# Reordering the chunks of a gated projection stage, and the splits, transposes and table load around it

### What does this kernel compute?

```python
for l in range(2):
    ...                                             # mixer, added to h
    hm = rms_norm(h, g_mlp[l])
    h = h + jnp.square(jax.nn.relu(hm @ w_mlp_in[l])) @ w_mlp_out[l]     # 1024 -> 4096 -> 1024
    gate = jax.nn.sigmoid(rms_norm(h, g_ple[l]) @ w_ple_gate[l])         # 1024 -> 1024
    h = h + gate * (p[l] @ w_ple_proj[l])                                # 256 -> 1024
```

### Which lines change?

In the gated stage the projection's chunk moves from the last place to the third, between the second and the third gate chunk, in the weight stream as well. ScalarE copies the projection's result out of `tb` into `p_out`, and VectorE multiplies from there. The transposes of the lower half for the next stage now stand ahead of the last tile of the last gate chunk, and the transposes of the second half stand earlier in the first gate chunk. The wait for the whole of `h` ahead of the next stage's first transposes is gone. ScalarE loads the table for the sigmoid by an instruction of its own ahead of the first wait for a gate tile. In the MLP one low split that stood at the start of the gated stage is done at the end of the MLP; for that each low split of the loop moves one place ahead, so that the order in a turn is split, hidden layer, split as before, with every index of a split one higher.

```diff
@@ -237,7 +237,8 @@
             for _ in columns_by_steps(pe, *args, **kw):
                 pass
 
-        def rows(pe, c, dst, src, kts, n, start, stop, i=0, view=None, acc_done=None, after=None, before_last=None):
+        def rows(pe, c, dst, src, kts, n, start, stop, i=0, view=None, acc_done=None, after=None, before_last=None,
+                 before_at=None):
 
 
             pe.wait_ge(lo_done, c + 1 + RAW * i)
@@ -250,7 +251,7 @@
             for t, nn, kt in order:
                 a_hi = src(kt)[:, 0, t * P:(t + 1) * P]
                 a_lo = src(kt)[:, 1, t * P:(t + 1) * P]
-                if before_last is not None and (t, nn, kt) == (TT - 1, n - 1, 0):
+                if before_last is not None and (t, nn, kt) == (before_at or (TT - 1, n - 1, 0)):
                     before_last()
                 if after is not None and (t, nn) == (0, 0):
                     after(kt)
@@ -304,8 +305,6 @@
             if last_kind in (None, "bridge"):
                 for t in range(TT):
                     flip(pe, n, t, 0)
-            if last_kind == "ple":
-                h_ready(pe, n, 1, 1)
             flip(pe, n, 0, 1)
             if n == 0:
                 flip(pe, n, 1, 1)
@@ -515,11 +514,12 @@
                                   ALU.subtract).then_inc(hid_lo, 1)
 
             hidden(0, 0)
+            split_lo(dve, c, SPLIT)
             with dve.Fori(0, (PAIRS_A - 1) // 3) as i:
                 for j in range(3):
-                    split_lo(dve, c, 2 * j + SPLIT, i)
+                    split_lo(dve, c, 1 + 2 * j + SPLIT, i)
                     hidden(j + 1, 1 + 2 * j, i)
-                    split_lo(dve, c, 1 + 2 * j + SPLIT, i)
+                    split_lo(dve, c, 2 + 2 * j + SPLIT, i)
             residual(dve, n, c + CHUNKS_MLP - 1, row_scale)
 
 
@@ -655,26 +655,51 @@
 
 
 
+        GATE = (0, 1, 3, 4)
+        PROJ = 2
+
         def ple_pe(pe, l, c, n):
-            for j in range(4):
+
+            for j in range(2):
                 pe.wait_ge(*when("x_lo", (n, j)))
-                rows(pe, c + j, acc_tn, lambda kt: xT[:, 2 * j + kt, :, :], 2, 2, j == 0, j == 3,
-                     view=wide, acc_done=("gate", c) if j == 3 else None,
-                     before_last=(lambda: flip(pe, n, 1, 1)) if j == 0 else None)
+                gate_rows(pe, c, n, j)
             pe.wait_ge(*when("p_lo", l))
-            rows(pe, c + 4, lambda t, nn: tb[:, 2 * nn + t, :], lambda kt: cat[:, 6 + kt, :, :], 2, 2, True, True, view=wide,
-                 acc_done=c + 4, before_last=flip_lower(pe, n))
+            pe.wait_ge(*when("x_lo", (n, 3)))
+            rows(pe, c + PROJ, lambda t, nn: tb[:, 2 * nn + t, :], lambda kt: cat[:, 6 + kt, :, :], 2, 2, True, True, view=wide)
+            for j in range(2, 4):
+                gate_rows(pe, c, n, j)
+
+        def gate_rows(pe, c, n, j):
+            before = (lambda: flip(pe, n, 1, 1)) if j == 0 else None
+            if j == 3:
+                lower = flip_lower(pe, n)
+
+                def before():
+                    pe.wait_ge(*when("proj", (c, 1, 1)))
+                    if lower is not None:
+                        lower()
+            rows(pe, c + GATE[j], acc_tn, lambda kt: xT[:, 2 * j + kt, :, :], 2, 2, j == 0, j == 3,
+                 view=wide, acc_done=("gate", c) if j == 3 else None, before_last=before, before_at=(0, 1, 0) if j == 0 else None)
+
+        p_out = cut(5120, TT, D)
 
         def ple_act(act, l, c, n):
             act.wait_ge(*when("p_in", l))
             act.activation(cat[:, 6:8, 0, :], p_in, ACT.Copy).then_inc(*sig("p_hi", l))
-            for j in range(4):
+            for j in range(3):
                 split_hi(act, c, j + SPLIT)
+            used(act, c + PROJ)
+            for nn in range(2):
+                for t in range(TT):
+                    act.activation(p_out[:, t, nn * 512:(nn + 1) * 512], tb[:, 2 * nn + t, :], ACT.Copy)\
+                       .then_inc(*sig("proj", (c, t, nn)))
+            split_hi(act, c, 3 + SPLIT)
             act.wait_ge(*when("rstd", n))
+            act.preload_act_table_set("sigmoid_and_others")
             for nn in range(2):
                 for t in range(TT):
                     if (t, nn) == (1, 1):
-                        used(act, c + 3)
+                        used(act, c + GATE[3])
                     else:
                         act.wait_ge(*when("acc_done", (("gate", c), t, nn)))
                     act.activation(xn[:, t, nn * 512:(nn + 1) * 512], acc[:, 2 * t + nn, :], ACT.Sigmoid,
@@ -690,12 +715,11 @@
                     if (t, nn) == (1, 1):
                         if n + 1 != BRIDGE:
                             x_low(dve, n + 1, 0)
-                        used(dve, c + 4)
-                    else:
-                        dve.wait_ge(*when("acc_done", (c + 4, t, nn)))
+                    dve.wait_ge(*when("proj", (c, t, nn)))
                     dve.wait_ge(*when("gate", (l, t, nn)))
-                    g, hv = xn[:, t, nn * 512:(nn + 1) * 512], h[:, t, nn * 512:(nn + 1) * 512]
-                    dve.tensor_tensor(g, tb[:, 2 * nn + t, :], g, ALU.mult).then_inc(*sig("own", ("ple", l, t, nn)))
+                    part = slice(nn * 512, (nn + 1) * 512)
+                    g, hv = xn[:, t, part], h[:, t, part]
+                    dve.tensor_tensor(g, p_out[:, t, part], g, ALU.mult).then_inc(*sig("own", ("ple", l, t, nn)))
                     dve.wait_ge(*when("own", ("ple", l, t, nn)))
                     dve.tensor_tensor(hv, hv, g, ALU.add).then_inc(*sig("h_new", (n + 1, t, nn)))
 
@@ -1853,7 +1877,7 @@
                     dve.tensor_copy(bfc[:, 1, :], cst[:, C_CAUSNEG:C_CAUSNEG + P])
                     dve.tensor_copy(bfc[:, 2, :], cst[:, C_STRNEG:C_STRNEG + P]).then_inc(*sig("masks", 0))
                 else:
-                    if last_kind not in ("bridge", "ffn"):
+                    if last_kind not in ("bridge", "ffn", "mlp"):
                         split_lo(dve, c, -2 + SPLIT)
                     if kind not in ("bridge", "mlp"):
                         split_lo(dve, c, -1 + SPLIT)
@@ -1947,8 +1971,8 @@
         w_out = row_chunks(a["w_out"][l])
         out.extend(w_out[2:] + w_out[:2])
         woven([column_chunks(a["w_mlp_in"][l])], row_chunks(a["w_mlp_out"][l]))
-        out.extend(row_chunks(a["w_ple_gate"][l]))
-        out.extend(row_chunks(a["w_ple_proj"][l]))
+        w_gate = row_chunks(a["w_ple_gate"][l])
+        out.extend(w_gate[:2] + row_chunks(a["w_ple_proj"][l]) + w_gate[2:])
 
     def swiglu(f, i):
         gu = a[f + "_w_gate_up_2"][i]
```

### Where does the old version spend its time?

How to read it: one execution, slowest core, us unless ns; L and a number is a source line. 1 busy time by engine, 2 the same in 40 slices (tenths; PEclk the granted TensorE clock), 3 DMA queues, 4 the chain that set the end, 5 groups by cost and what they waited for, 6 DMA issues and landing times.

```text
span 2783.6 us, 38348 instructions
## 1 busy us (share of the span) xinstructions
PE 2654.8 (95%) x14970; PEld 2271.9 (82%) x14970; DVE 1745.5 (63%) x1901; ACT 1342.4 (48%) x1554; POOL 6.8 (0%) x17
## 2 busy tenths in 40 slices
PE   7899998999899999999999999999789999999998
PEld 7688786887788988888887888887668888888887
DVE  6666676666666656666666666666536666666665
ACT  5444454444544545454444544544435454454543
POOL 0000000000000000000000000000000000000000
PEclk9899997999999999999999999999879999999999
DMA  7255442554455335555533455554305555543452
GB/s 281 76 184 182 174 167 76 184 182 173 158 187 194 139 106 201 191 176 189 194 139 119 168 195 181 182 191 156 114 31 197 182 180 187 190 162 124 170 184 73
DMA packets 63479, 454.95 MB, mean 163 GB/s; under 512 B 7104, under 2 KB 7360, under 8 KB 8848
## 3 DMA queue, kind: packets, MB, share of 16 engines
q1 hardware_dynamic: 61920, 448.82, 45.3%
q0 software_dynamic: 1024, 3.51, 0.4%
q10 hardware_dynamic: 432, 1.13, 0.1%
HBM read 452.38 MB, written 1.05 MB: 163 GB/s over the span
## 4 chain that ended last, share of the span: by engine, by line
PE 86%; DVE 6%; ACT 5%; issue 2%; DMA 1%; SPq 0%; DVEq 0%; ACTq 0%
PE tb L450 23%; PE tb L448 13%; PE acc L258 9%; PE acc L260 9%; PE acc L259 9%; PE tb L447 3%; ACT w_hi L200 2%; DVE w_lo L207 2%; PE acc L227 2%; PE acc L229 1%; PE acc L230 1%; PE tb L289 1%; PE acc L771 1%; PE acc L773 1%; PE acc L772 1%
## 5 line engine op out<-in xcount | busy, mean ns | idle before, releaser
L207 DVE TENSOR_TENSOR w_lo<-raw,w_hi 128x2048 fp32r<-128x2048 f32 x426 | 975.1, 2291 | 376.6 <-ACT w_hi L200 375.7
L200 ACT ACTIVATE w_hi<-raw 128x2048 fp32r<-128x2048 f32 x426 | 814.3, 1912 | 368.2 <-PE acc L260 303.8
L450 PE MATMUL tb<-xT,w_hi 128*128 128x512 f32 x2772 | 988.3, 396 | 0.0
L448 PE MATMUL tb<-xT,w_lo 128*128 128x256 f32 x3168 | 819.1, 279 | 0.0
L448 PEld LDWEIGHTS tb<-xT,w_lo 128*128 128x128 f32 x3168 | 597.2, 189 | 33.8
L450 PEld LDWEIGHTS tb<-xT,w_hi 128*128 128x128 f32 x2772 | 521.2, 188 | 106.7
L258 PE MATMUL acc<-w_hi,cat 128*128 128x512 f32 x1024 | 403.1, 394 | 6.7 <-issue 3.5
L260 PE MATMUL acc<-w_lo,cat 128*128 128x512 f32 x1024 | 400.0, 391 | 0.0
L259 PE MATMUL acc<-w_hi,cat 128*128 128x512 f32 x1024 | 399.9, 391 | 0.0
L258 PEld LDWEIGHTS acc<-w_hi,cat 128*128 128x128 f32 x1024 | 193.0, 189 | 46.7 <-issue 4.0
L260 PEld LDWEIGHTS acc<-w_lo,cat 128*128 128x128 f32 x1024 | 192.8, 188 | 40.8
(11 more groups left out here) (309 smaller groups left out, 3340.4 us busy)
## 6 DMA issues: line engine op xcount, KB each, us to landing
raw<-in_stream SPq DMA_DIRECT2D x426, 1024.0 KB, 4.8
h<-in_x SPq DMA_DIRECT2D x2, 512.0 KB, 5.1
gain<-in_gains POOLq DMA_DIRECT2D x2, 512.0 KB, 9.3
xn<-in_gates POOLq DMA_DIRECT2D x2, 512.0 KB, 8.7
out<-xn SPq DMA_DIRECT2D x2, 512.0 KB, 2.7
cst<-in_consts ACTq DMA_DIRECT2D x1, 960.5 KB, 12.5
big<-in_pT POOLq DMA_DIRECT2D x2, 256.0 KB, 3.0
gain<-in_gains POOLq DMA_DIRECT2D x1, 320.0 KB, 3.8
```

What stands on the lines that cost most here:

```text
L200: act.activation(w_hi[:, k % SPLIT, :], raw[:, k % RAW, :], ACT.Copy).then_inc(hi_done, 1)
L207: dve.tensor_tensor(w_lo[:, k % SPLIT, :], raw[:, k % RAW, :], w_hi[:, k % SPLIT, :], ALU.subtract).then_inc(lo_done, 1)
L448: last = pe.matmul(banks[f][:, 0:SEQ], lo, xT[:, kt, 0, :], start=False, stop=False)
L450: last = pe.matmul(banks[f], hi, both, start=False, stop=kt == KT - 1)
```

### What were the times without the change?

| | |
|---|---|
| time, median of 3 runs | 2787.2 us (2786.41 to 2787.54) |
| the profiled execution's own time | 2785.38 us |
| its span | 2783.6 us |
| mean granted clock of TensorE | 0.975 |
| TensorE busy with matmuls | 2654.8 us, 95% of the span |
| VectorE busy | 1745.5 us, 63% |
| ScalarE busy | 1342.4 us, 48% |
| the chain that ended last: PE, DVE, ACT, issue | 86%, 6%, 5%, 2% |

### What was predicted before the run?

TensorE was taken to bound the stretches that change. Plus 7.8 us for the MLP turns, minus about 0.8, made plus 7.0 us: 2794.2 us, 0.25% slower, range 2789.5 to 2797.5.

### Did it help?

Change in run time: +0.36%.

The changed kernel takes 2798.59 us (median of 7 runs, 2793.47 to 2802.78), beside 2787.88 us (7 runs, 2786.41 to 2793.72) for the kernel before on the same chips. The ratio is 1.0036, with a 95% interval of 1.0024 to 1.0047: slower by 0.24% to 0.47%, some 6.7 to 13.1 us. The profiled execution has a span of 2794.5 us at a mean granted clock of 0.974, 10.9 us more than before.

The account below looks back on a forecast made before the run.

Parts of the forecast that it names:

- the MLP loop loses time: MLP loop: VectorE's low split delays the hidden layer's addition, so TensorE starts the next "up" late; plus 7.8 us.
- a turn's loss: MLP loop: each turn loses about 0.28 us, in fourteen turns of each of two MLPs, 28 in all.
- release and restart: MLP turn, between the addition's end and TensorE's next "up": some 0.2 us, estimated from overlaps of the profile's rows.
- The MLP's end: After the last turn: hidden layer 4.0 us later, last "down" 2.4 us late; with another split, 2.9 of 3.30 us eaten.
- the split ahead of the residual: End of the MLP: another VectorE split ahead of the residual adds about 0.5 us.
- The gated stage's end: Earlier table load and copy help, last sigmoid and next high halves wait: first stage gains about nothing, second about 0.5 us.

### Why was the prediction right in its cause and wrong in its size?

The main cause of the slowdown is the new order of VectorE's work in the MLP loop: the addition that empties the bank for the next "up" chunk stands behind a low split of 2.29 us. TensorE then waits in each of 28 turns, which take 11.36 us instead of 10.99, 10.4 us together. With the splits' old order put back and the rest of the change kept the kernel took 2780.0 us, against 2798.59 with all of it and 2787.88 before; with only the addition moved ahead of the split it took 2784.9 us and its turns 10.99.

- **That the MLP loop loses time was forecast and holds.** The forecast placed the addition's end 5.54 us after the start of the "down" chunk; the turn at 276 us of the trace after shows 281.27 - 275.74 = 5.53. In the kernel before, TensorE started the next "up" 5.44 to 5.45 us after that start, so it now has to wait. VectorE is busy only 62% of the span and in that turn idle for 2.89 us just ahead of the split; it still sets the pace, since it does its work in the order of its program. The Trainium skill, "PSUM — Partial Sum Buffer", section "Engine vs sequencer instructions", says that VectorE's queue is strictly first in, first out. By that rule the addition cannot pass the split, and the trace agrees: its input was there when ScalarE's copy ended at 276.54, and it started at 280.59.
- **The step that failed is the size of a turn's loss.** The forecast worked out 0.28 us for one turn and took it for all 28, 7.8 us; measured are 0.37 on average, 10.4 us. For a turn like the one worked out it was close: release and restart were put at 0.2 us, and the release (0.12 us from the addition's end to the weight load) with the wider first step (0.33 instead of 0.23) come to 0.22, so with the addition's end at 5.53 us such a turn loses about 0.3. Two other kinds of turn were missed. In the first turn of each MLP, where VectorE had two splits in a row (4.58 us) ahead of the addition, 0.84 us were lost (10.44 before, 11.28 after). In one of three of the others ScalarE's copy starts 0.28 us after the "down" and not 0.20, as it did in the kernel before; there the addition ends 5.61 us after that start, and the turn loses about 0.4 (rows of the kernel after below). The thirteen turns behind the first lose 0.34 us each on average. Of the 2.6 us that the forecast of the turns lacks, the two first turns make 1.1 and the other 26 make 1.5. On the release, the Trainium skill, "Perfetto Trace Analysis", section "DVE / Act Engine Instruction (TENSOR_ADD, Activation, etc)", says that the time at which a signal becomes visible to other engines lies behind the end that the profiler reports; by that a wait costs more than the rows' ends say, and the 0.12 us agree.

```profile
162.46 4.58 DVE L207 TENSOR_TENSOR w_lo<-raw,w_hi 128x2048 fp32r<-128x2048 f32 x2 [1.11 <-ACT w_hi L200]
...
264.27 0.39 PE L259 MATMUL acc<-w_hi,cat 128*128 128x512 f32 x1
...
264.55 0.60 ACT L485 ACTIVATE big<-tb 128x512 f32<-128x512 f32 x1 [2.88 <-PE tb L449]
...
269.20 0.68 DVE L507 TENSOR_TENSOR big<-tb,big 128x512 f32<-128x512 f32 x1
```

- **The MLP's end was forecast well.** The last "down" was to start 2.4 us late and starts 2.25 us late (7.49 us behind ScalarE's last copy in the MLP, 5.24 before). For the split ahead of the residual 0.5 us more were forecast; the first MLP shows a wait of 0.31 us there, the second none. So most of what TensorE's wait of 3.30 us for a low split at the start of each gated stage gives by vanishing is spent again.
- **The gated stage's end was forecast in its mechanism and not in its size.** The last sigmoid waits for the last gate tile, the next high halves stand behind it, and TensorE waits 2.07 us there. From the transposes to the next mixer's first matmul it takes 4.97 us (365.84 to 370.81) where it took 4.45 (361.42 to 365.87), so this end loses 0.5 us where nothing was forecast; the first stage as a whole came out even (49.39 us from the last copy, 49.47 before). The end of the second stage was to gain 0.5 us. With the splits' old order that stage became 2.77 us shorter, and the wait that shrank from 3.30 to 0.58 us makes 2.72 of them, so its end gained next to nothing. In the changed kernel the second stage lost 0.4 (46.78, before 46.42): after TensorE's wait of 2.09 us for the last "down" its clock was granted at the lower level for a few us, which cost 1.5 us in the profiled execution. The forecast took 0.8 us off for both stages, which is 0.4 at the start of each; the 0.5 of the second end is not in that sum.
- **The time lies above the range.** 2798.59 us is 4.4 us above the forecast of 2794.2 and 1.1 above the range's top, 2797.5. Of the 4.4 us, 2.6 are the turns, 1.1 the stages behind them (forecast at minus 0.8, plus 0.3 in the traces), and 0.7 the kernel before, which took 2787.88 us over 7 runs where the sum began at 2787.2. The range was also too narrow for the spread: executions of the changed kernel lie between 2793.47 and 2802.78 us, their mean granted clock between 0.971 and 0.976.
- **Where the gain of the rest went.** The other parts of the change make the kernel faster, by 0.32% (0.23% to 0.42%) with the splits in their old order. Among them the earlier transposes shrink the wait of 3.30 us at the start of the gated stage to 0.58 without any split moved, so the split that was moved ahead had at most 0.58 us in each stage left to win.

What stays open: the medians differ by 18.6 us between the change with and without its new split order, while the traced stages explain 10.4 us of turns and 2.1 and 3.1 us between the last turn and the next stage, 15.6 us. Of these 3.1 us, 1.5 are the fall of the clock, and whether it comes in every execution is not shown. The rest lies within the intervals, and its cause is open.

### What carries over to other kernels?

Before an operation is moved ahead on an engine that is far from busy, look at what it passes: the operation that frees a buffer for the bottleneck belongs in front of work that is needed only a turn later. A loop's cost is best read from the spacing of the same operation from turn to turn, since a list of waits can miss a gap of 0.3 us that comes 28 times. A seam that one part of a change already closes is not worth a second price; cost each part as if the others were done.

### What did the runs show of the hardware?

At the last "down" of the second MLP, after TensorE's wait of 2.09 us there, the granted clock fell. The stretches of 2 us after that wait (us, then busy time of PE, PEld, DVE, ACT and POOL, the granted clock, the DMA share and GB/s), of the kernel after:

```profile
680.00:682.00 2.00, 0.41 (x2) 0.36 (x3) 0.84 (x2) 1.81 (x2) 0.00 (x0) 1.00 0.80 287
682.00:684.00 2.00, 2.00 (x7) 1.57 (x6) 1.35 (x1) 0.62 (x1) 0.00 (x0) 0.55 0.55 229
684.00:686.00 2.00, 2.00 (x7) 1.57 (x6) 1.60 (x2) 0.00 (x0) 0.00 (x0) 0.59 0.00 0
686.00:688.00 2.00, 2.00 (x13) 1.67 (x12) 1.15 (x2) 0.00 (x0) 0.00 (x0) 1.00 0.81 283
```

A clock of 0.55 to 0.59 means that most of these stretches ran at the lower level, 1.2 GHz. Eight matmul steps took 3.35 us (682.16 to 685.51) where eight at 0.227 us take 1.82. At the same place in the first MLP, after a wait of 2.08 us, the clock stayed at 1.00. With the splits' new order alone it was the other way: behind the wait of 2.09 us in the first MLP the clock was 0.50 in the stretch from 334 to 336 us, and in the second it stayed at 1.00. In the changed kernel the clock also fell behind the wait of 2.07 us at the end of the first gated stage (row below), where the kernel before, after a wait of 1.55 us, kept 1.00.

```profile
372.00:374.00 2.00, 2.00 (x11) 2.00 (x11) 0.77 (x2) 0.49 (x2) 0.00 (x0) 0.50 0.00 0
```

So a wait that is new in a kernel can cost more than its own length, and not in every place.
